# Rounding weight tiles on ScalarE instead of GpSimd in the long chain of matrix products

### What does this kernel compute?

```python
def merge_branches(ya, yr, gate_logits, w_branch_attn, w_branch_rwkv, w_out):
    ga, gr = jnp.split(jax.nn.sigmoid(gate_logits), N_BRANCHES, axis=-1)
    return (ga * (ya @ w_branch_attn) + gr * (yr @ w_branch_rwkv)) @ w_out

def sq_relu_mlp(h, w_up, w_down):
    return jnp.square(jax.nn.relu(h @ w_up)) @ w_down
...
    x = x + gate1 * merge_branches(ya, yr, gl, w_branch_attn, w_branch_rwkv, w_out)
    x = x + gate2 * sq_relu_mlp(modulate(rmsnorm(x, norm2_g), shift2, scale2), w_mlp_up, w_mlp_down)
...
    x = rmsnorm(x, norm_f_g)
...
    z = h @ mla_w_in[j]
```

### What was edited?

The cast that writes the high part moves from GpSimd to ScalarE, as an activation Copy, at the head of ScalarE's step for the tile before; GpSimd keeps the subtraction that writes the low part. A semaphore `w_first` counts the high parts, and `w_split` now counts low parts alone.

```diff
+        self.w_first = C.sem("w_first")
...
             if n >= 2:
-                sp.wait_ge(self.w_split, 2 * (n - 1))
+                sp.wait_ge(self.w_split, n - 1)
...
             pool.wait_ge(self.w_ready[j], parts[j])
-            if n >= 2:
-                pool.wait_ge(self.done, n - 1)
-            nc.gpsimd.tensor_copy(self.w_hi[:, j, 0:kt, :], self.raw[:, j, 0:kt, :]).then_inc(self.w_split, 1)
-            pool.wait_ge(self.w_split, 2 * n + 1)
+            pool.wait_ge(self.w_first, n + 1)
             nc.gpsimd.tensor_tensor(self.w_lo[:, j, 0:kt, :], self.raw[:, j, 0:kt, :],
                                     self.w_hi[:, j, 0:kt, :].bitcast(F32), ALU.subtract).then_inc(self.w_split, 1)
...
-            pe.wait_ge(self.w_split, 2 * n + 2)
+            pe.wait_ge(self.w_split, n + 1)
...
+        parts = [0, 0]
+
+        def first(n):
+            j, kt = n % 2, tiles[n]["kt"]
+            parts[j] += 16 * tiles[n].get("parts", 1)
+            act.wait_ge(self.w_ready[j], parts[j])
+            if n >= 2:
+                act.wait_ge(self.done, n - 1)
+            nc.scalar.activation(self.w_hi[:, j, 0:kt, :], self.raw[:, j, 0:kt, :], ACT.Copy).then_inc(self.w_first, 1)
+
         if gated:
             load_gate(0)
+        first(0)
+        first(1)
         for n, t in enumerate(tiles):
+            if 1 <= n < len(tiles) - 1:
+                first(n + 1)
             j, kind = n % 2, t["kind"]
```

### Where does the old version spend its time?

How to read it: one execution, slowest core, us unless ns; L and a number is a source line. 1 busy time by engine, 2 the same in 40 slices (tenths; PEclk the granted TensorE clock), 3 DMA queues, 4 the chain that set the end, 5 groups by cost and what they waited for, 6 DMA issues and landing times. The chain is left out here.

```text
span 4315.1 us, 48499 instructions
## 1 busy us (share of the span) xinstructions
PE 3621.7 (84%) x17780; PEld 2786.2 (65%) x17780; DVE 2015.5 (47%) x2961; ACT 1123.5 (26%) x2207; POOL 1339.2 (31%) x1081
## 2 busy tenths in 40 slices
PE   6898969997999997899999998847799759882757
PEld 3776758876888885678888886624366436661444
DVE  3377714553443447583354332033666452328533
ACT  4244412441222224221111101012244221214212
POOL 1226676113133204566666664400000011000020
PEclk9988888996998999999999999868699659996578
DMA  4354552213233304323333333314322120220020
GB/s 145 100 155 143 148 157 87 67 47 104 74 108 97 89 26 150 110 83 98 98 94 92 98 98 92 90 39 141 97 58 51 52 81 15 88 79 22 23 89 39
DMA packets 517847, 380.11 MB, mean 88 GB/s; under 512 B 103809, under 2 KB 465270, under 8 KB 517654
## 3 DMA queue, kind: packets, MB, share of 16 engines
q1 hardware_dynamic: 501078, 325.73, 26.2%
q0 software_dynamic: 10528, 38.15, 2.7%
q10 hardware_dynamic: 6048, 13.63, 0.9%
HBM read 279.72 MB, written 97.19 MB: 87 GB/s over the span
## 5 line engine op out<-in xcount | busy, mean ns | idle before, releaser
L2853 PE MATMUL psum<-place,place 128*128 128x512 f32 x1536 | 619.9, 404 | 94.3 <-POOL place L2829 54.0
L2854 PE MATMUL psum<-place,place 128*128 128x512 f32 x1536 | 609.7, 397 | 0.0
L2855 PE MATMUL psum<-place,place 128*128 128x512 f32 x1536 | 609.7, 397 | 0.0
L2829 POOL TENSOR_TENSOR place<-place,place 128x1024 fp32r<-128x1024 f32 (+1 forms) x208 | 487.7, 2345 | 16.6
L2853 PEld LDWEIGHTS psum<-place,place 128*128 128x128 f32 x1536 | 296.0, 193 | 175.3 <-POOL place L2829 61.4
L2827 POOL CAST place<-place 128x1024 fp32r<-128x1024 f32 (+1 forms) x208 | 208.9, 1004 | 585.2 <-PE psum L2855 362.1
L2854 PEld LDWEIGHTS psum<-place,place 128*128 128x128 f32 x1536 | 296.7, 193 | 63.5 <-issue 2.6
L2855 PEld LDWEIGHTS psum<-place,place 128*128 128x128 f32 x1536 | 295.5, 192 | 63.5
L1827 PE MATMUL psum<-place,place 128*128 128x512 f32 x590 | 234.1, 397 | 120.2 <-POOL place L1797 93.1
L659 PE MATMUL psum<-place,place 128*128 128x512 f32 (+1 forms) x712 | 289.0, 406 | 50.7 <-POOL place L617 34.3
L1795 POOL CAST place<-place 128x1024 fp32r<-128x1024 f32 x16 | 20.6, 1290 | 830.0 <-DMA place<-in_w_out 739.6
(11 more groups left out here) (312 smaller groups left out, 6702.0 us busy)
## 6 DMA issues: line engine op xcount, KB each, us to landing
place<-in_w_mlp_up SPq DMA_DIRECT2D x64, 512.0 KB, 4.1
place<-in_w_mlp_down SPq DMA_DIRECT2D x64, 512.0 KB, 3.9
chunked<-place SPq DMA_DIRECT2D x64, 320.0 KB, 3.6
place<-in_w_in SPq DMA_DIRECT2D x34, 512.0 KB, 5.3
solve<-in_w_ada POOLq DMA_DIRECT2D x32, 512.0 KB, 5.1
place<-in_w_out SPq DMA_DIRECT2D x32, 512.0 KB, 4.1
place<-in_mla_w_in SPq DMA_DIRECT2D x32, 512.0 KB, 4.1
place<-chunked SPq DMA_DIRECT2D x40, 256.0 KB, 5.0
```

Of the source, the lines that this page charges most:

```text
L2829: nc.gpsimd.tensor_tensor(self.w_lo[:, j, 0:kt, :], self.raw[:, j, 0:kt, :], self.w_hi[:, j, 0:kt, :].bitcast(F32), ALU.subtract).then_inc ...
L2853: pe.matmul(ps, self.w_hi[:, j, k, :], hi, start=(k == 0), stop=False)
L2854: pe.matmul(ps, self.w_hi[:, j, k, :], lo, start=False, stop=False)
L2855: mm = pe.matmul(ps, self.w_lo[:, j, k, :], hi, start=False, stop=(k == kt - 1))
```

### What were the times without the change?

| | |
|---|---|
| median of 3 runs | 4334.4 us (4328.12 to 4343.74) |
| profiled execution, its time and span | 4316.77 us, 4315.1 us |
| granted TensorE clock, mean | 0.881 of full speed |
| TensorE busy | 3621.7 us (84%) |
| VectorE busy | 2015.5 us (47%) |
| GpSimd busy | 1339.2 us (31%) |
| ScalarE busy | 1123.5 us (26%) |

### What was predicted before the run?

TensorE was taken to bound the long stage, with GpSimd's work mostly hidden. Losses of 18 us on relu tiles and 10 and 6 us at the stage's ends gave +34 us, so 4368 us, range 4338 to 4404.

### What happened to the run time?

The edit cost 0.6% of the run time.

The changed kernel took 4360.4 us as the median of 20 runs (4332.31 to 4370.21), against 4334.64 us of 20 runs before (4296.53 to 4343.74). The ratio is 1.006, with a 95% interval of 1.0041 to 1.008: the change made the kernel slower.

A forecast was written before the change was run, and what follows sets the result against it.

The forecast's parts named there:

- TensorE as the bound, GpSimd's work hidden: Long stage: TensorE sets the pace, GpSimd mostly waits for matmuls to free the weight buffer, 362.1 of 585.2 us idle.
- The relu chain: Relu tiles: rounding starts after ScalarE's copy, weights ready about 5.75 us after buffer free, period 5.44; 18 us over 64 tiles.
- Late loads at both ends: First and last tiles of the stage: waits for weight DMA now stand in ScalarE's order, delaying its other work; 10 and 6 us.
- The way to the other side: Undisturbed VectorE fits the relu chain into 5.44 us, earlier weights shorten the stage's ends: 4315 us; over 0.3% faster given 0.10.

### Why was the prediction right?

**The outcome, and its main cause.** I had forecast 4368 us, 34 more than before; the runs gave 4360.4 against 4334.64, 26 more. The main cause is the place of the rounding in ScalarE's program: behind a relu tile's eviction, VectorE's square and the copy that waits for it. With the rounding moved ahead of that copy, and still on ScalarE, the kernel took 4340.46 us (ratio to before 1.0008, 0.9983 to 1.0033). With only the 64 roundings that follow relu tiles on ScalarE it took 4362.66 us (1.0069, 1.0037 to 1.01), and with exactly those 64 back on GpSimd 4341.32 us (1.002, 0.9999 to 1.004). The MLP stretch, the 136 tiles between the first and the last matmul that sums a norm's squares, took 756.7, 781.9 and 761.1 us in these three, against 761.9 before and 782.6 with the change.

The sign and the cause were right; that the sum came as near as it did was partly luck. Of the 34 us, 18 were for the relu tiles and 16 for late loads at both ends of the stage. The tiles of the MLP stretch lost 20.6 us, of which 6.9 lie where a norm is woven in, which I had not priced; of the 16 us little can be found.

**TensorE as the bound, GpSimd's work hidden.** This held. Taking 168 us of busy time from GpSimd in the MLP stretch (493.10 to 325.21) sped nothing up in the changed kernel.

**The relu chain: 0.3 us for each of 64 tiles, 18 us.** I had said that the rounding starts only behind the copy, so that the weights come a little later than one tile's period. The mechanism was right, and its size nearly, through two errors that cancelled, which is luck. I had the weights ready 5.75 us after the buffer is free. The trace has 5.47 (eviction at 2076.70, low part done at 2082.17): the square takes 0.69 us, not 0.99, since nothing of GpSimd's runs beside it, and the rounding 1.04 in place of my 1.1. But I compared that with the 5.44 us of one tile, by which it would hardly matter. With two buffers the loop runs from one eviction to the next but one: 5.47 us to the weights, then 5.88 until that tile is evicted at 2088.05, since the matmuls must start and drain within it. That is 11.35 us in place of 2 x 5.44 = 10.88, a loss of 0.24 per tile. The eviction times of the 136 tiles span 776.72 us with the change and 756.08 before, 20.6 more; less the 6.9 below, that leaves 13.7 us for the other tiles.

**The norms: not priced.** In the first tiles of each segment's MLP, ScalarE's order also has a norm's work ahead of the rounding, for which the prediction has no term. Here the copy is followed by a wait for VectorE, two norm operations (L2992) and only then the rounding, 4.78 us after the eviction at 1915.85; this is the changed kernel's ScalarE (L2909 evicts, L2911 copies, L2879 rounds):

```profile
1915.85 0.60 ACT L2909 ACTIVATE place<-psum 128x512 f32<-128x512 f32 x1 [2.83 <-PE psum L2853]
1917.21 0.63 ACT L2911 ACTIVATE place<-place 128x512 fp32r<-128x512 f32 x1 [0.76 <-DVE place L2955]
1919.33 1.39 ACT L2992 ACTIVATE place<-place,mod 128x512 fp32r<-128x512 f32 x2 [1.49 <-DVE place L3008]
1920.63 1.04 ACT L2879 ACTIVATE place<-place 128x1024 fp32r<-128x1024 f32 x1
```

The first eight evictions of each segment's MLP spanned 46.68 and 44.75 us before, and 49.33 and 49.03 with the change: 6.9 us more. Before, the late evictions caught up at the end of the eight, the last ones 4.74 and 3.36 us apart:

```profile
1918.34 0.58 ACT L2897 ACTIVATE place<-psum 128x512 f32<-128x512 f32 x1
...
1923.08 0.58 ACT L2897 ACTIVATE place<-psum 128x512 f32<-128x512 f32 x1
...
1926.44 0.60 ACT L2897 ACTIVATE place<-psum 128x512 f32<-128x512 f32 x1 [1.20 <-PE psum L2855]
```

With the change they are 7.54 and 5.44 apart. TensorE had waited only for evictions in the first segment's norm tiles (5.2 us in 3 waits from 1879 to 1935); with the change it waits for weights there (7.6 us in 5 waits from 1909 to 1965), which is the likely reason why the evictions no longer catch up.

**Late loads at both ends: 10 and 6 us.** I had allowed these for roundings that wait for their load in ScalarE's order, ahead of other work there. This step failed in its size: little of it is seen. The first stretch of the stage (the tiles ahead of the MLP stretch) went from 211.3 to 212.6 us, and in an execution in which nothing in it was changed it took 209.8: 1.3 to 2.8 us in place of 10. I saw only the loss there. ScalarE's order does delay the first part: the first copy of a gate_add tile comes 98.1 us after the first matmul of the stretch (1744.13 less 1646.0) in place of 94.6 (1712.90 less 1618.3). But the gate_add tiles win it back: the last copy comes at 162.4 in place of 164.3 us, since VectorE's add takes 759 in place of 1254 ns there. The last stretch (the next block's input product) went from 239.4 to 236.5 us, but its length goes with the granted clock, which was 0.88 before and 0.91 after. At like clock it is a little longer with its rounding on ScalarE: at 0.91 it took 236.5 us with the change and 235.1 with only the 64 roundings that follow relu tiles on ScalarE, and at 0.88 it took 241.5 with the rounding ahead of the copy and 239.4 before. That makes some 2 us in place of 6, an estimate, as the clock is given to 0.01 only. These are single executions, and the kernel with only the 64 followers of relu tiles back on GpSimd, which keeps the rounding at both ends on ScalarE, has a ratio whose interval reaches from 0.9999 to 1.004, or up to 17 us; a small loss at the ends is not ruled out.

**The way to the other side.** I had said that an undisturbed VectorE could let the relu chain fit into the period. VectorE was undisturbed, and that was worth 0.3 us in the chain (the copy starts 1.35 us after the eviction in place of 1.66), too little against the copy and the rounding behind it. With the rounding ahead of the copy the chain did fit (weights ready 4.09 us after the eviction), although VectorE's last operation was disturbed again (2.46 us).

### What carries over to other kernels?

This is drawn from one kernel. Work that moves to an engine with time to spare also takes on that engine's order: count from the event that frees the buffer to the moment when the result is ready, with every wait that stands ahead of it in the program. With two buffers compare that time, plus the time of the step that uses the buffer, its start and drain among it, with two periods and not with one. Here that was 5.47 + 5.88 = 11.35 us behind the copy, which exceeds 10.88, and 4.09 us instead of 5.47 ahead of it, which fits. If it does not fit, the place in the order is worth more than the choice of the engine: here moving one instruction ahead of another's wait took off the whole loss of 20.7 us in that stretch.

### What did the runs show of the hardware?

A two-input VectorE operation that meets GpSimd's work ended about 0.55 us after GpSimd did in the cases read here. VectorE before the change:

```profile
2057.63 0.99 DVE L2943 TENSOR_TENSOR place<-place 128x512 f32<-128x512 f32 x1 [1.65 <-ACT place L2897]
2059.39 2.03 DVE L2946 TENSOR_TENSOR place<-place,place 128x512 fp32r<-128x512 f32 x1 [0.77 <-ACT place L2899]
```

GpSimd's cast ended at 2058.08 and the square at 2058.62; its subtraction ended at 2060.87 and VectorE's at 2061.42. Where GpSimd has no work beside them, as after the change, each takes 0.69 us. It goes the other way too: GpSimd's subtraction at 2058.16 began while the square ran and took 2.71 us, where one that met nothing took 2.39. Over the stage several VectorE groups were slow before, and after the change, in which GpSimd's subtraction mostly starts behind them, they are short. Three of them, first before, then after:

```profile
L2946 DVE TENSOR_TENSOR place<-place,place 128x512 fp32r<-128x512 f32 x64 | 118.1, 1846 | 49.6 <-ACT place L2899 49.6
L2938 DVE TENSOR_TENSOR place<-place,solve 128x512 f32<-128x512 f32 x28 | 67.5, 2412 | 19.6 <-ACT solve L2890 19.6
L2929 DVE TENSOR_TENSOR solve<-solve,place 128x512 f32<-128x512 f32 x16 | 20.1, 1254 | 0.5
```

```profile
L2958 DVE TENSOR_TENSOR place<-place,place 128x512 fp32r<-128x512 f32 x64 | 44.3, 693 | 49.5 <-ACT place L2911 49.5
L2950 DVE TENSOR_TENSOR place<-place,solve 128x512 f32<-128x512 f32 x28 | 19.4, 693 | 19.6 <-ACT solve L2902 19.6
L2941 DVE TENSOR_TENSOR solve<-solve,place 128x512 f32<-128x512 f32 x16 | 12.1, 759 | 0.5
```

The Trainium skill, in "SBUF — State Buffer", section "Who interferes with whom", says that a VectorE instruction with two SBUF inputs contends with a GpSimd instruction that reads SBUF. By that page the later one is blocked; the trace agrees, with 2.03 us for an operation of 0.69 that ends just behind GpSimd's. The order in time decides here: with the rounding ahead of the copy, GpSimd's subtraction starts first again (2071.76, done 2074.16), and VectorE's last operation of a relu tile takes 2.46 us and ends 0.54 us behind it.

The rounding of 128x1024 to fp32r takes 1.04 to 1.06 us on ScalarE and 1.04 us on GpSimd, so for this operation no time was to be won by the choice of the engine alone.
